# Input stage of a hybrid decoder block: squares and norms a group of tiles ahead, twelve input buffers

### What does this kernel compute?

```python
def _rmsnorm(x, g):
    xf = x.astype(jnp.float32)
    y = xf * lax.rsqrt(jnp.mean(xf * xf, axis=-1, keepdims=True) + NORM_EPS)
    return (y * g.astype(jnp.float32)).astype(x.dtype)

def reference(x, norm_mix_g, w_in, w_att_out, w_pool_grp, pool_scale, w_pool_out, w_out,
              norm_mlp_g, w_mlp_in, w_mlp_out, norm_final_g):
    dt = x.dtype
    offs = np.cumsum([ATT_WIDTH, ATT_WIDTH, ATT_WIDTH, POOL_WIDTH, D_MODEL]).tolist()
    h = x
    for l in range(DEPTH):
        u = _rmsnorm(h, norm_mix_g[l])
        z = jnp.einsum('bsd,dn->bsn', u, w_in[l])
        q, k, v, pz, ga, gp = jnp.split(z, offs, axis=-1)
        a = _attention_branch(q, k, v).astype(dt)
        p = _pool_branch(pz, w_pool_grp[l], pool_scale[l]).astype(dt)
        merged = (jax.nn.sigmoid(ga) * jnp.einsum('bsc,cd->bsd', a, w_att_out[l])
                  + jax.nn.sigmoid(gp) * jnp.einsum('bsc,cd->bsd', p, w_pool_out[l]))
        h = h + jnp.einsum('bsd,de->bse', merged, w_out[l])
        m = _rmsnorm(h, norm_mlp_g[l])
        hid = jnp.square(jax.nn.relu(jnp.einsum('bsd,df->bsf', m, w_mlp_in[l])))
        h = h + jnp.einsum('bsf,fd->bsd', hid, w_mlp_out[l])
    return _rmsnorm(h, norm_final_g)
```

### Which lines change?

- Twelve input buffers instead of six. The six new ones lie on space of the second attention group's keys and values, so GpSimd writes the ones of that group after the last norm.
- PE order in a group: chain 0, two turns of the next group, chain 1, a turn, chain 2, a turn, chain 3. Before, every chain but those of the last group had a turn behind it. The first four chains of a group are k, q, k, q instead of k, k, q, q.
- ScalarE squares by the table `SQUARES`, up to about a group further on, and empties the chains of a group in that group's own turn of the loop. VectorE norms by the table `NORMS`, and turns the next group's tiles between the chains of this one.
- Which engine empties a chain: VectorE has the k chains of c = 0 and those of c = 1 with even T, ScalarE all other chains of the eight groups; in `LAST_IN` they alternate.
- Loads: the second tile goes ahead of the norm's gains. GpSimd issues the first weights once the first tile is in, the second weights right after them, the fourth and fifth after norm 26 and the sixth and seventh after norm 32.

```diff
--- before.py
+++ after.py
@@ -17,7 +17,7 @@
 
 DIL = (1, 4, 16)
 NFG = 8
-NX = 6
+NX = 12
 NXN = 4
 NST = 2
 NPT = 8
@@ -84,7 +84,7 @@
 def group_chains_in(T):
 
     if T < 4:
-        return [("k", 2, 0, T), ("k", 2, 1, T), ("q", 2, 0, T), ("q", 2, 1, T)]
+        return [("k", 2, 0, T), ("q", 2, 0, T), ("k", 2, 1, T), ("q", 2, 1, T)]
     v_main = v_pairs(2, 16, 32)
     return [("kh", 2, 0, T - 4), v_main[2 * (T - 4)], ("kh", 2, 1, T - 4), v_main[2 * (T - 4) + 1]]
 
@@ -94,13 +94,23 @@
 
 def input_order():
 
+
     out = [("tr", i) for i in range(4)]
     for T in range(8):
-        for s, chain in enumerate(group_chains_in(T)):
-            out.append(chain)
-            if T < 7:
-                out.append(("tr", 4 * T + 4 + s))
+        chains = group_chains_in(T)
+        tiles = [("tr", 4 * T + 4 + s) for s in range(4)] if T < 7 else []
+        out += [chains[0]] + tiles[0:2] + [chains[1]] + tiles[2:3] + [chains[2]] + tiles[3:4] + [chains[3]]
     return out + LAST_IN
+
+
+
+
+SQUARES = {0: ([4], [6]), 1: ([8, 10], [12]), 2: ([14, 16], [18]), 3: ([20], [22]), 4: ([24], [26]), 5: ([28], [30]),
+           6: ([], []), 7: ([], [])}
+
+NORMS = {0: ([4, 5], [6], [7], []), 1: ([8, 9], [10, 11], [12], [13, 14])}
+for T in range(2, 7):
+    NORMS[T] = ([], [4 * T + 7], [4 * T + 8] if T < 6 else [], [4 * T + 9, 4 * T + 10] if T < 6 else [])
 
 
 
@@ -194,8 +204,8 @@
         if key[0] == "tr":
             B.take(key, ALLB, "dve")
         else:
-            n += key[0] == "v"
-            B.take(key, ALLB, "dve" if key[0] == "k" or key[0] == "v" and n % 2 else "act")
+            n += key in LAST_IN
+            B.take(key, ALLB, "dve" if key[0] == "k" and (key[2] == 0 or key[3] % 2 == 0) or key in LAST_IN and n % 2 else "act")
     for gi in (2, 1, 0):
         n = 0
         for slot in range(SLOTS[gi]):
@@ -290,7 +300,7 @@
 
 
         uTh = V(112, 32 * KB, BF16, "p (k t) -> p k t", k=8)
-        xs = [V(144 + 4 * i, 4 * KB) for i in range(NX)]
+        xs = [V(144 + 4 * i if i < 6 else 182 + 4 * (i - 6), 4 * KB) for i in range(NX)]
         xn = [V(168 + 2 * i, 2 * KB, BF16) for i in range(NXN)]
         gmix_b = V(176, 4 * KB)
         junk_a = V(180, 2 * KB, BF16)
@@ -726,18 +736,28 @@
 
             act.wait_ge(eps_set, 1)
             act.activation(out=first_ln, in_=eps_c, func=AF.Ln)
+            def squares(i):
+                square(i)
+                square(i + 1)
+                one_over_root(i)
+
+            def out_of(keys):
+                for key in keys:
+                    if by[key] == "act":
+                        chain_out(key)
+
+            squares(0)
+            squares(2)
             for T in range(8):
-                before = group_chains_in(T - 1) if T else []
-                for s in range(4):
-                    square(4 * T + s)
-                    if s % 2:
-                        one_over_root(4 * T + s - 1)
-                        for key in before[s - 1:s + 1]:
-                            if by[key] == "act":
-                                chain_out(key)
-            for key in group_chains_in(7) + LAST_IN:
-                if by[key] == "act":
-                    chain_out(key)
+                first, second = SQUARES[T]
+                chains = group_chains_in(T)
+                for i in first:
+                    squares(i)
+                out_of(chains[0:2])
+                for i in second:
+                    squares(i)
+                out_of(chains[2:4])
+            out_of(LAST_IN)
 
             def reciprocal_of(u):
 
@@ -870,20 +890,39 @@
 
             dve.memset(eps_c, 1e-6).then_inc(eps_set, 1)
             dve.wait_ge(gmix_in, 16)
-            for T in range(8):
-                before = group_chains_in(T - 1) if T else []
-                normed(4 * T)
-                normed(4 * T + 1)
-                for s in range(4):
-                    for key in before[s:s + 1]:
-                        if by[key] == "dve":
-                            chain_out(key)
-                    turned_out(4 * T + s)
-                    if s < 2:
-                        normed(4 * T + s + 2)
-            for key in group_chains_in(7) + LAST_IN:
-                if by[key] == "dve":
-                    chain_out(key)
+            def out_of(keys):
+                for key in keys:
+                    if by[key] == "dve":
+                        chain_out(key)
+
+            for i in (0, 1):
+                normed(i)
+            for i in (0, 1):
+                turned_out(i)
+            for i in (2, 3):
+                normed(i)
+            for i in (2, 3):
+                turned_out(i)
+            for T in range(7):
+                chains = group_chains_in(T)
+                first = 4 * T + 4
+                for i in NORMS[T][0]:
+                    normed(i)
+                turned_out(first)
+                turned_out(first + 1)
+                out_of(chains[0:1])
+                for i in NORMS[T][1]:
+                    normed(i)
+                turned_out(first + 2)
+                out_of(chains[1:2])
+                for i in NORMS[T][2]:
+                    normed(i)
+                turned_out(first + 3)
+                out_of(chains[2:3])
+                for i in NORMS[T][3]:
+                    normed(i)
+                out_of(chains[3:4])
+            out_of(group_chains_in(7) + LAST_IN)
 
             for gi in (2, 1, 0):
                 t0 = first_tile[gi]
@@ -1050,8 +1089,8 @@
                     pool.memset(Qz[gi][rows, h, :].bitcast(F32), 0.0).then_inc(zero_set, 1)
 
             pool.dma_start(out=ident_b, in_=ident_d).then_inc(ident_in, 16)
+            pool.wait_ge(x_in[0], 16)
             weights(0)
-            pool.wait_ge(xn_done, 2)
             weights(1)
             zero_rows(2)
             pool.wait_ge(zero_set, 4)
@@ -1059,11 +1098,13 @@
             weights(2)
             pool.wait_ge(hone_in, 16)
             set_ones(2)
-            set_ones(1)
             pool.wait_ge(xn_done, 26)
-            for i in range(3, 7):
+            for i in range(3, 5):
                 weights(i)
             pool.wait_ge(xn_done, 32)
+            set_ones(1)
+            for i in range(5, 7):
+                weights(i)
             emptied(pool, [("tr", 31)])
             pool.tensor_copy(out=uThl, in_=uTh[:, :, 1920:2048]).then_inc(uthl_done, 1)
             full(pool, INPUT[-1])
@@ -1119,8 +1160,9 @@
                              ).then_inc(btab_in[gi], 16)
 
             load_x(0)
+            load_x(1)
             sp.dma_start(out=gmix_b, in_=gmix_d).then_inc(gmix_in, 16)
-            for i in range(1, 8):
+            for i in range(2, 8):
                 load_x(i)
             sp.dma_start(out=hone, in_=hone_d).then_inc(hone_in, 16)
             for i in range(8, 32):
```

### What did one profiled run look like?

One profiled execution on the slowest core, in us unless ns is written; L12 is line 12 of the kernel. 1 busy time (PEld: TensorE's weight loads), 2 busy tenths in 40 slices (PEclk: granted clock), 3 DMA queues, 4 the chain that ended last, 5 costly groups with the idle time before them and its releaser, 6 DMA issues.

```text
span 1032.4 us, 16524 instructions; the slowest of 8 cores (1024.1 to 1032.4 us)
## 1 busy us (share of the span) xinstructions
PE 964.0 (93%) x5498; PEld 510.7 (49%) x5498; DVE 596.4 (58%) x826; ACT 354.0 (34%) x623; POOL 57.8 (6%) x65
## 2 busy tenths in 40 slices
PE   1767899999998899999999999999999999999997
PEld 1334687657785544444444434444444444444443
DVE  3456515568676644444456735748384757566487
ACT  4355427854575622222222422030303021211343
POOL 2040020010100100000000100000000000000000
PEclk9989999999998899999999999999999999999999
DMA  9555533150421496012067770040505050500034
GB/s 229 160 143 163 103 62 43 23 78 5 58 32 22 60 254 75 1 21 38 4 152 168 111 121 1 8 75 1 82 1 82 1 83 1 82 1 1 13 152 163
DMA packets 64016, 74.13 MB, mean 72 GB/s; under 512 B 19904, under 2 KB 48704, under 8 KB 63936
## 3 DMA queue, kind: packets, MB, share of 16 engines
q0 software_dynamic: 36704, 32.18, 22.3%
q1 hardware_dynamic: 27232, 40.90, 13.3%
HBM read 92.67 MB, written 8.39 MB: 98 GB/s over the span
## 4 chain that ended last, share of the span: by engine, by line
PE 85%; DMA 5%; DVE 4%; ACT 3%; issue 3%; DVEq 0%; ACTq 0%; SPq 0%; POOLq 0%
PE psf L399 62%; PE psf L443 8%; PE psf L447 6%; PE psf L454 3%; DMA arena<-arena 2%; DMA arena<-w_in 2%; ACT arena L718 1%; PE psf L477 1%; DVE arena L861 1%; PE psf L525 1%; DMA arena<-xh 1%; PE psf L468 1%; PE psf L519 1%; PE psf L557 1%; DVE arena L931 1%
## 5 line engine op out<-in xcount | busy, mean ns | idle before, releaser
L399 PE MATMUL psf<-arena 128*128 128x512 bf16 x3072 | 665.1, 380 | 2.2 <-DMA arena<-arena 2.2
L399 PEld LDWEIGHTS psf<-arena 128*128 128x128 bf16 x3072 | 300.8, 98 | 366.1 <-issue 5.3
L990 DVE SCALAR_TENSOR_TENSOR arena<-psf,arena 128x512 f32<-128x512 f32 x224 | 166.8, 750 | 30.7 <-PE psf L399 12.3
L820 ACT ACTIVATE arena<-psf 128x512 f32<-128x512 f32 x128 | 76.4, 597 | 312.4 <-PE psf L399 312.4
L978 DVE SCALAR_TENSOR_TENSOR arena<-psf,arena 128x512 bf16<-128x512 f32 x128 | 88.5, 692 | 138.7 <-ACT arena L820 138.6
L443 PE MATMUL psf<-arena 128*128 128x512 bf16 (+1 forms) x480 | 119.0, 389 | 16.5 <-DVE arena L868 9.7
L948 DVE TENSOR_TENSOR arena<-psf,arena 128x512 f32<-128x512 f32 x64 | 44.3, 692 | 97.2 <-PE psf L399 97.2
L782 ACT ACTIVATE arena<-arena 128x512 bf16<-128x512 f32 (+1 forms) x98 | 60.2, 620 | 64.3 <-DVE arena L911 35.3
L805 ACT ACTIVATE arena<-psf 128x512 f32<-128x512 f32 x64 | 38.1, 597 | 123.5 <-PE psf L399 123.5
L443 PEld LDWEIGHTS psf<-arena 128*128 128x128 bf16 x480 | 46.1, 101 | 63.0 <-issue 24.5
L447 PE MATMUL psf<-arena 128*128 128x256 bf16 x552 | 65.9, 273 | 0.0
(11 more groups left out here) (69 smaller groups left out, 506.4 us busy)
## 6 DMA issues: line engine op xcount, KB each, us to landing
arena<-xh SPq DMA_DIRECT2D x48, 512.0 KB, 8.3
arena<-w_m POOLq DMA_DIRECT2D x16, 1024.0 KB, 14.8
arena<-w_in POOLq DMA_DIRECT2D x20, 512.0 KB, 8.2
y<-arena SPq DMA_DIRECT2D x16, 512.0 KB, 2.7
arena<-w_out POOLq DMA_DIRECT2D x1, 2048.0 KB, 24.9
arena<-btab SPq DMA_DIRECT2D x3, 512.0 KB, 3.8
arena<-w_po POOLq DMA_DIRECT2D x4, 384.0 KB, 7.2
arena<-gmix_b SPq DMA_DIRECT2D x1, 512.0 KB, 6.9
```

The source lines that it names most:

```text
L399: inst = pe.matmul(o, lhsT=l, rhs=r, start=i == 0, stop=i == len(pairs) - 1)
L820: act.activation(out=rtmp[no % 2], in_=w512(ps), func=AF.Relu).then_inc(relu_done, 1)
L990: dve.scalar_tensor_tensor(out=hbuf[s][:, hs], in0=w512(full(dve, key)), scalar=r2[:, s:s + 1], in1=hbuf[s][:, hs], op0=ALU.mult, op1=ALU. ...
```

### How long did it take before?

| | |
|---|---|
| median of 3 runs | 1032.92 us (1031.91 to 1033.01) |
| the profiled execution | 1034.1 us, span 1032.4 us on core 1 |
| spans of the cores | 1024.1 to 1032.4 us |
| mean granted TensorE clock of the cores | 0.983 to 0.991 |
| busy over the span | TensorE matmul 93%, VectorE 58%, ScalarE 34%, GpSimd 6% |

### What was expected?

TensorE was taken as the bound after the input stage, so gains there should reach the end. Gains of 27 and about 4 us, less charges of 2 and 9 us, gave -20 us: 1012.5 us, in 1004 to 1022 us.

### Did it help?

About level: a run takes 0.35% more time than it did.

The changed kernel takes 1035.97 us against 1032.41 us for the kernel before, median of ten runs each; the ratio is 1.0035, with a 95% interval from 1.0024 to 1.0046. The forecast was 1012.5 us. The profiled execution took 1036.13 us, with a span of 1034.6 us on core 6; its cores' spans are 1026.4 to 1034.6 us at a mean granted clock of 0.975 to 0.984. Some executions are slower because the cores of one or both dies show a lower granted clock; ratios, intervals and percentages leave these out, while the medians count all. The kernel before, timed again beside the experiments, took 1031.81 and 1031.98 us, so a difference between an experiment and the changed kernel is good to about 1 us.

What follows compares the result with a forecast made beforehand.

Steps and rivals of the forecast that it cites:

- the mechanism and its size in a late group: Between groups: taking squares and normalisation off TensorE's path leaves its 9.07 us as a group's limit; full removal gives 27 us.
- the term for the first chains: Start of the input stage: 2 us charged for a later first chain, as first weights now start after the first tile.
- 59 us of full share in 103.65 us: Loads from 24.91 to 128.56 us: a DMA share of 0.57, which is 59 us at a full share.
- squares run up to a group ahead: Input stage: squares up to a group early, with twelve buffers and kept-back chains, take the series between groups off the path.
- groups that take about 10 us: Input stage: 9 us charged because groups take about 10 us instead of 9.
- the clock's part: Input stage: about 4 us more gained where a granted clock of 0.83 stretched the work.
- The way to be slower that was named: Early weights and loads collide, first chains start 10 us late, coupled waits stay as long: 1043 us; slower given 0.03.

### Why was the prediction wrong?

The prediction was 1012.5 us, a gain of 20 us; the kernel became slower, 1035.97 us against 1032.41 us, ratio 1.0035 (1.0024 to 1.0046).

**The main cause.** The gain in the late groups was spent in the first ones. (Four tiles of tokens are a group; TensorE turns each tile and makes four chains a group, of k and q in the first four groups. ScalarE squares the tiles and empties the q chains, VectorE norms the tiles.) The weights of q landed at 42.37 us, 35.34 us after they were asked for, and TensorE's first q chain began at 42.89 us instead of 34.39; then the first squares that could have run ahead stood behind the emptying of that very chain. In the kernel before those weights were in at 34.25 us, and the chain stood third. Each of the two was undone alone: with the tiles from 8 on held back until those weights were in, the kernel took 1020.4 us; with the squares of tiles 4 to 11 ahead of the first q chain's emptying, 1019.1 us; with both, 1006.8 us. So the two together cost the changed kernel about 29 us, which is more than the 23.5 us by which the forecast was off.

**What was right: the mechanism and its size in a late group.** It was said that the series of squares, reciprocal root and norm between two groups keeps TensorE idle, and that without it a group would take TensorE's own 9.07 us, about 10 with losses. A late group took 8.75 us instead of 12.06, with 8.70 us of TensorE busy. From the first v chain to the end of the eight groups (91.14 to 128.56 us before, 103.39 to 132.22 us after) the changed kernel needed 28.8 us instead of 37.4.

**Wrong, the term for the first chains.** The prediction charged 2 us for a later first chain. The first k chain was indeed 2.5 us late (27.38 instead of 24.91 us), but it never asked when the second set of weights would land, and which chain would want it. The diff moves q from third to second place and lets the tile loads go twice as deep. The cost was paid at the first q chain: 8.5 us later, and with one chain less done. With the order k, k, q, q put back the kernel took 1025.0 us; with six buffers 1024.4 us; and twelve buffers by themselves (with the ones that their place needs written later) made the kernel before about 6 us slower (1038.39 us, ratio 1.0059, 1.0042 to 1.0077).

**Why more buffers delay weights.** Weights and tiles are on two queues of the same 16 DMA engines. From 27 to 43 us of the changed kernel the two queues, q1 with the tiles and q0 with the weights, moved (packets, MB, share of the engines):

```profile
q1 hardware_dynamic: 1109, 4.01, 75.6%
q0 software_dynamic: 943, 0.47, 25.7%
```

Almost one packet of weights for one of tiles, but a weights' packet carries 0.5 KB and a tile's 3.6 KB, so the weights get about a tenth of the bytes for as long as tiles are waiting. By 24 us six norms were done and had made room for tiles 12 to 17 as well, so eighteen tiles were asked for before the weights were in; with six buffers it would be twelve. Four kernels together show that the buffers, far more than the time of issue, decide when those weights land (us; within a pair of equal buffers the landing differs by 0.7 and 1.9 us):

| second weights | asked for | landed |
|---|---|---|
| kernel before, six buffers | 15.97 | 34.25 |
| changed kernel with six buffers | 6.95 | 33.59 |
| kernel before with twelve buffers | 14.64 | 40.47 |
| changed kernel, twelve buffers | 7.03 | 42.37 |

```profile
15.97 18.28 DMA arena<-w_in
6.95 26.64 DMA arena<-w_in
```

The Trainium skill, "DMA: Bandwidth & Descriptors", section "Queues, rings and completion order", says that an engine goes round robin over its queues packet by packet; the counts above agree, 943 packets to 1109. The prediction had looked only at a total (59 us of full share in 103.65 us) and concluded that there was room. There was, but not before 43 us: from 28 to 43 us the share is 1.01 (0.58 in the kernel before):

```profile
28.00:43.00 15.00, 3.81 (x24) 2.01 (x24) 1.89 (x3) 0.00 (x0) 0.00 (x0) 0.70 1.01 282
```

TensorE is busy 3.81 of these 15 us, and ScalarE not at all: tiles 6 to 11 come in, and it stands at a q chain that isn't there. That they could be squared in this time is shown by the run with the squares first, where ScalarE took up the last of them at 31.46 us and was done at 33.3, with the weights just as late.

**Wrong, that squares run up to a group ahead.** The prediction said that squares up to a group early take the series of squares and norm off TensorE's path, and took the reach that the order of the squares has in the later groups for all. In the first group ScalarE squares tiles 4 and 5, empties the first q chain, squares 6 and 7, empties the second q chain, and only then squares 8 to 11. The run ahead is built up during groups that still pay the old series: TensorE waited 6.36 us before 52.44 us and 4.74 us before 66.02 us for a norm. With the squares of tiles 4 to 11 put first both waits were gone, and the next for a norm, at tile 10, was 1.00 us, while the weights were as late as before. The third group's first chain was held 5.42 us more, in the same way: VectorE had to norm tile 12, whose squares stood behind another q chain, before it could copy out the turn of tile 11. What was forecast as "groups that take about 10 us" were two groups in 54.0 us (27.38 to 81.39 us; 30.2 us before, 24.91 to 55.09 us) and six in 50.8 us (73.5 us before). So the lag rose to 26.3 us at the third group, and 22.6 us of it were won back.

**Wrong, the clock's part.** The prediction counted on about 4 us back from a higher granted clock. TensorE was busy 76.41 us over the eight groups instead of 76.34: nothing came back. The granted clock, 0.93 over this stretch before, was 0.82. It was 0.50, the lower of its two levels (1.2 GHz instead of 2.4), from 34 to 38 us, after TensorE had gone idle, and still in the chains behind the waits, as from 53.3 to 56.7 and from 81.4 to 84.8 us; much of that lay over idle time, but the chains behind the waits took 3.2 to 3.6 us where 1.73 us is their time at full clock, as they had behind the waits of the kernel before. The clock follows the waits: with tiles held and squares first TensorE was busy 73.16 us for the eight groups, at 0.94, so about 3 of the 4 us did come back there.

**The way to be slower that was named** was this one in kind: early weights and loads that collide, and waits that stay coupled. It was given 3%. The prediction looked at the weights by when they are issued, and not by what else is asked for at that time.

**What stays open.** The new time of issue of the two sets of weights was not undone by itself. With six buffers the changed kernel's first chain is 1.6 us later than before (26.50 against 24.91 us), so most of the 2.5 us at the first chain is not the buffers'; whether it is the weights' time of issue or the order of the first tiles isn't shown. Of the 5.42 us at the third group about 2.7 us are, by an estimate, the late square, and 2.7 us a norm of 3.96 us instead of 1.28 beside a GpSimd instruction. With the tiles held and the squares first that norm took 2.45 us and the wait was 3.91 us, which leaves the same 2.7 us; neither was taken away alone.

### What carries over to other kernels?

When a change lets loads run deeper, list every other transfer that is in flight at that time, and ask which of them an engine needs first: here the deeper stream took its turn packet for packet, and the small packets lost. When work is said to run ahead, follow each in-order program through its first turns, where nothing is ahead yet: one wait for a late operand in front of the work undoes it for the engines behind. A gain per group read from the steady part is worth nothing until the fill has been summed apart.

### What did the runs show of the hardware?

Two queues on the same engines were served nearly packet for packet (943 to 1109 in 16 us) at 0.5 and 3.6 KB a packet. The second set of weights landed at 34.25 and 33.59 us beside the stream of six buffers, and at 40.47 and 42.37 us beside that of twelve, though within each pair it was asked for 7.6 to 9.0 us apart.

The first chain of the changed kernel took 3.42 us at a recorded granted clock of 1.00, as long as later chains at 0.50; no run shows why.

A norm of 1.28 us took 3.96 us on VectorE while GpSimd's multiplication of the ones ran, from 75.42 to 80.86 us in the changed kernel:

```profile
75.42 5.44 POOL L1079 TENSOR_SCALAR arena<-arena 128x2048 bf16<-128x2048 bf16 x1 [0.18 <-POOL arena L1076]
76.25 3.96 DVE L881 SCALAR_TENSOR_TENSOR arena<-arena 128x1024 bf16<-128x1024 f32 x1 [3.39 <-ACT arena L735]
```

In two other kernels, the changed one with the chains in the order k, k, q, q, and the one with the tiles held and the squares first, a norm met the same instruction at another moment:

```profile
63.68 5.45 POOL L1079 TENSOR_SCALAR arena<-arena 128x2048 bf16<-128x2048 bf16 x1 [0.19 <-POOL arena L1076]
63.75 4.74 DVE L881 SCALAR_TENSOR_TENSOR arena<-arena 128x1024 bf16<-128x1024 f32 x1 [2.65 <-ACT arena L735]
...
48.56 5.44 POOL L1079 TENSOR_SCALAR arena<-arena 128x2048 bf16<-128x2048 bf16 x1 [0.18 <-POOL arena L1076]
50.90 2.45 DVE L881 SCALAR_TENSOR_TENSOR arena<-arena 128x1024 bf16<-128x1024 f32 x1 [3.39 <-ACT arena L735]
```

Begun 0.07, 0.83 and 2.34 us after the GpSimd instruction, the norm took 4.74, 3.96 and 2.45 us: each time it ended 0.64 or 0.65 us before that instruction did, as if it could only run once the other was nearly through.

The Trainium skill, "Advanced Engine Details and Errata", section "VectorE Performance Modes", says that GpSimd shares VectorE's second SBUF port, so that GpSimd instructions and two-port VectorE instructions block each other. The traces agree in that the norm's end follows the GpSimd instruction; whether this norm counts as a two-port instruction the section doesn't say, and no run here took the GpSimd instruction away.
